# A fused decoder layer on eight cores: the sample's state units one place later in the merges, two late transposes moved into the seam, and the pooling rows loaded before the last diagonal store

## The chip, the cores and the metric

The kernel runs on the 8 cores of one Trainium2 chip. Every core runs the same program on its own share: one prompt of the batch of 8, and 16 of the 128 sample sequences. A core has five instruction streams that synchronise only by semaphores: TensorE (PE), VectorE (DVE), ScalarE (ACT), GpSimd (POOL) and SyncE (SP), which here only issues DMAs. The metric is the device time in microseconds of the slowest core.

## The reference, cut to what matters

One decoder layer is computed for a prompt (2048 rows for each core) and for a sample group (16 sequences of 8 rows for each core), both with the same weights:

```
h = RMSNorm(x)
u_pool, z_pool, z_ssd, xbc, dt, q, z_att, gates = split(h @ w_in)
y_pool = group_linear(windowed_mean(u_pool) - u_pool) * scale * silu(z_pool)
y_ssd  = RMSNorm(SSD(conv(xbc), dt) * silu(z_ssd))       # recurrent state, chunks of 128
y_att  = attention(q, memory) * silu(z_att)
merged = sum over b of sigmoid(gate_b) * (y_b @ w_b_out)
y      = RMSNorm(x + merged @ w_out)
```

For the sample, the SSD part is one chunk of 8 rows on top of a stored state. With D the part inside the chunk (the "diagonal part") and h0 the stored state, for each of four groups:

```
y_ssm = D + exp(cumsum) * (C . h0)
h_new = decay * h0 + x^T . B         # (4 groups, 8 heads, 64, 128) for each sequence
```

The state is read and written once: 64 units for each core (4 groups x 16 sequences), each unit a 128x512 fp32 tile of 256 KB.

## The kernel before, in words

The prompt is worked through in four tiles of 512 rows, t = 0 to 3. A tile has three stretches:

- the **seam**: the projection of dt, the first eight convolution chunks (`pe_conv`, n = 0 to 7), and between them the output projection of the tile before (`pe_out`), then what the scan needs first;
- 16 **slots**: the scan, the attention and the remaining input projections;
- the **merge**: gates and output projections of the three branches. The list `MERGE` has 42 entries, each a chain of 8 or 16 matmuls of 128x512. After every second entry comes a **place**, i = 0 to 20, in which each engine may run a piece of the sample's work (`pe_place`, `act_place`, `dve_place`, `pool_place`). Place i follows the entries 2i and 2i+1.

All orders are written out by hand. Each engine runs its program strictly in order, so whatever waits holds all that is behind it.

In merge 0 the places hold the sample's convolution, its diagonal part and its pooling branch. In merges 1 to 3 they hold the state units: merge 1 has 32 units (groups 0 and 1, two at a place), merges 2 and 3 have 16 each (one at a place). `units(t, i)` says which units a place has. For one unit, SP loads h0 into one of 5 buffers (9 in merge 3), ACT casts it to bf16 (`s_h0b`), POOL multiplies it by the decay (`s_h0n<-s_h0n,s_cdg`), PE makes the product x^T B from the masked B (`s_Bm`, made on POOL for four units at a time) and C . h0 (four matmuls of 128x8), DVE adds the product, and SP stores it. SP's program has store n, then load n+4 into the buffer of unit n-1, which waits for the landing of store n-1. The group loads that precede them (`s_xdg`, `s_Bg`, `s_Cg`, `s_cdg`) are issued when the buffers of the scan come free.

When a group's 16 units are through, ACT copies the sum (`s_yoT`), PE transposes it, DVE scales it, adds the diagonal part (`*_sS_rows`) and multiplies by the gate (`s_yv`, `dve_sS_gated`); PE transposes again and ACT squares and copies (`*_sS_yT`), and SP stores the result (`sys<-s_ysT`). Before the seam overwrites these buffers, ACT, DVE and POOL wait for that store in `sample_out`, after their last convolution chunk and before the first z projection, the first `cb` and the first state decay. At the seam's start they wait in `sample_done` for the last state stores.

The next tile's normalisation also runs in the merge: SP loads rows (`xt<-xp`, j = 0 to 3, two buffers), ACT squares, DVE makes the mean, POOL the root, DVE `xn`, PE transposes. The root and `xn` of j = 0 and 1 follow the entries 25 and 33; j = 2 and 3 follow from entry 38 on. In `sp_merge` the load of j = 3 stands behind the merge's last state store.

In merge 0 the pooling branch reads the rows `u` (four DMAs, `s_u<-spx`) and the history (`r_in`: two DMAs early, one, `s_pxB<-stpx`, late). The buffer of `u` lies over that of `s_xdt` and `s_xdd`, the buffer of `s_pxB` over that of `s_yd`, the diagonal part on its way to memory. The windowed sums (`pool_sL`) start at place 15, and DVE's `dve_sL_dT` there waits for them. The weights come as slabs of 1 MB in four slots, issued by POOL (`load_slabs`) when PE is done with the slot.

Of the kernel before, what the change touches and what calls it, by code (L numbers as in the profile page):

```python
# [190 lines left out]
def build():  # L191
# [1089 lines left out]
    def pe_seam(e, t):  # L1281
        new, old = t < 4, t > 0
        if new:
            for j in range(4):
                e.wait_ge(*freed("nt", t, j))
            pe_dt(e, t)

        for n in range(8 if new else 4):
            if new:
                pe_conv(e, t, n)  # L1290
                if n == 1:
                    pe_cumsum(e, t)
                if n == 3 and t == 0:
                    pe_ride(e, "BC0")
                if n in (5, 6) and t == 0:
                    pe_norm(e, "mem", n - 5)
            if old and (n < 4 if not new else 2 <= n < 6):
                pe_out(e, t - 1, n - 2 if new else n)
        if not new:
            return  # L1300
        if t == 0:
            pe_ride(e, "X0")
        for j in range(4):
            pe_z(e, t, 0, j)
        if t == 0:
            pe_ride(e, "ZS0")
            pe_mem(e)
        pe_cb(e, t, 0)
        pe_decay(e, t, 0, 0)
        pe_Bt(e, t, 0)  # L1310
        pe_decay(e, t, 0, 1)
        pe_xT(e, t, 0)
        pe_decay(e, t, 1, 0)
        pe_decay(e, t, 1, 1)

    def act_seam(e, t):
# [5 lines left out]
        for n in range(8 if new else 4):  # L1322
            if new:
                if n >= 3:
                    act_silu(e, t, n - 3)
                act_tap3(e, t, n)
                if n == 1:
                    act_cumsum(e, t)
                if n == 3 and t == 0:
                    act_ride(e, "BC0")  # L1330
                    for j in range(2):
                        act_norm(e, "mem", j)
                if n in (6, 7) and t == 0:
                    act_hT(e, "mem", n - 6, mhT, 256)
            if old and (n < 4 if not new else 3 <= n < 7):
                act_out(e, t - 1, n - 3 if new else n)
# [692 lines left out]
    def sp_out(e, t):  # L2029

        for j in range(2, 4):
            if t < 3:
                e.wait_ge(*at("xn", t + 1, j))
            e.dma(xr[j].a(0), xp_d.a((t * 512 + j * 128) * 1024, [1, 1024])).then_inc(*mark("xr%d_in" % j, t, j, by=16))
        if t < 3:
            sp_rows(e, t + 1)
        if t == 2:
            sp_sV_first(e)
        for j in range(4):
            e.wait_ge(*at("yo_p", t, j))  # L2040
            e.dma(y_p_d.a((t * 512 + j * 128) * 1024, [1, 1024]), xr[j].a(0)).then_inc(*mark("xr%d_out" % j, t, j, by=16))
# [743 lines left out]
    def sp_sL_first(e):  # L2785

        for g in range(4):
            e.wait_ge(*at("xdd%d_out" % (g % 2), g))
            e.wait_ge(*at("yd_out", g))
            e.wait_ge(*filled("syd", g))  # L2790
            e.wait_ge(*at("MT", "s", g, 1))
        for what in ("CT_out", "Btm_out", "cdN_out"):
            e.wait_ge(*at(what))
        e.wait_ge(*at("r_in", "r"))
        for g in range(4):
            e.wait_ge(*ride_out("QU%d" % g))
            e.dma(sm.u.a(g * 256, [1, 256]), spx("QU%d" % g, 256, 256)).then_inc(*mark("r_in", by=16))
        t_, n = sm.px_in[2]
        e.dma(t_.a(0), stpx_d.a(1472, [1, n * 368])).then_inc(*mark("r_in", by=16))

    def sp_sL(e, g):
        e.wait_ge(*at("r_in"))
        if g:
            e.wait_ge(*freed("sgrp", g - 1, 1))
        e.wait_ge(*ride_out("AP%d" % g))
        e.dma(sm.zp.a(0), spx("AP%d" % g, 256, 256)).then_inc(*mark("szp_in", g, by=16))

    def pool_sL(e, g):
        for half in range(2):
# [4 lines left out]
            def R(b_, a0, n):  # L2814
                t_, o = b_ if b_ is x_ else (b_, 0)
                return t_.a(o + a0, [23, 16], [1, n])
            e.wait_ge(*at("r_in"))
            e.cp(R(x_, 15, 8), sm.u.a(b8 * 128, [8, 16], [1, 8])).then_inc(*mark("phead", "s", g, half))
            e.wait_ge(*at("phead", "s", g, half))
            if b8:  # L2820
# [47 lines left out]
    def units(t, i):  # L2868

        per = len(GROUPS[t])  # L2870
        return range(FIRST[t] + i * per, FIRST[t] + (i + 1) * per) if i < 16 else range(0)

    def pe_place(e, t, i):
        if t == 0:
# [10 lines left out]
        else:  # L2885
# [4 lines left out]
                if n == 26:  # L2890
                    pe_sS_yT(e, n // 16 - 1)
            g = GROUPS[t][-1]
            if i == 17:
                pe_sS_rows(e, g)
            if i == 20:
                pe_sS_yT(e, g)

    def act_place(e, t, i):
# [15 lines left out]
        else:  # L2914
# [7 lines left out]
                if n == 27:  # L2922
                    act_sS_yT(e, n // 16 - 1)
            g = GROUPS[t][-1]
            if i == 16:
                act_sS_rows(e, g)
            if i == 20:
                act_sS_yT(e, g)

    def dve_place(e, t, i):  # L2930
# [17 lines left out]
        else:  # L2948
            for n in units(t, i):
# [2 lines left out]
                    dve_sS_rows(e, n // 16 - 1)  # L2952
                if n == 24:
                    dve_sS_gated(e, n // 16 - 1)
            if i == 17:
                dve_sS_rows(e, GROUPS[t][-1])
            if i == 20:
                dve_sS_gated(e, GROUPS[t][-1])
# [19 lines left out]
    def sp_merge(e, t):  # L2978
        if t == 0:
# [11 lines left out]
            for g in range(4):  # L2991
                sp_s_in(e, g)
                if g:
                    sp_s_yd(e, g - 1)
            sp_s_yd(e, 3)
            sp_sL_first(e)
            sp_nextnorm(e, t, 2)
# [4 lines left out]
        else:  # L3002
# [32 lines left out]
            if t < 3:  # L3035
                sp_nextnorm(e, t, 3, 4)
            sp_sS_z(e, gs[-1])
            sp_sS_yT(e, gs[-1])


    def sp_tail(e, part):
# [393 lines left out]
```

## Time and profile before

| what | value |
|---|---|
| median of 3 runs | 1707.12 us (1705.46 to 1717.01) |
| the profiled execution: its time / span of its slowest core (core 1) | 1712.89 us / 1711.4 us |
| spans of the other cores | 1691.0 to 1708.8 us |
| granted TensorE clock, mean, cores 0 to 7 | 0.924 to 0.930 |
| PE / DVE / ACT / POOL busy | 81% / 59% / 46% / 33% |
| DMA, mean | 162 GB/s; 278 MB in 76310 packets |

Busy shares are averages over stretches with different limits. In the timelines, a row's first number is the start in microseconds from the span's start; the bracket at its end is the time that the engine stood idle before the row, and what ended it. The profiled execution is 5.8 us above the median of the runs.

### The profile page before, as it was taken

To read this page: it belongs to the slowest core of one execution; us is meant where nothing else is said; L and a number is where in the kernel's file an instruction comes from. 1 tells how busy PE (TensorE), PEld (TensorE's weight loads), DVE (VectorE), ACT (ScalarE), POOL (GpSimd) and SP (SyncE) were. 2 spreads that over 40 slices of the span, in tenths; PEclk is the share of its full clock that TensorE was granted. 3 is DMA by queue.
4 is the path that set the end of the run, shared out by engine and by line. 5 is a ranking of instruction groups with operands and counts; after the bars stand their busy time and mean duration, and the time that the engine had idled before them with its cause. 6 is when DMAs were issued, how large, how long until landed. Compare 5 with 4: busy or idle time off the path is not lost.

```text
span 1711.4 us, 30021 instructions; the slowest of 8 cores (1691.0 to 1711.4 us)
## 1 busy us (share of the span) xinstructions
PE 1379.3 (81%) x9074; PEld 710.8 (42%) x9074; DVE 1012.7 (59%) x1611; ACT 795.1 (46%) x1570; POOL 566.5 (33%) x775
## 2 busy tenths in 40 slices
PE   2888989896895888776885877889986877898994
PEld 1444555442442444333343444444443433445543
DVE  4576776563675877444475755755476655863443
ACT  3665665341364665422354654642255554652221
POOL 5132344212332344643222322443212333443201
PEclk9999999998998999989998988999998988999997
DMA  8897989864689797577658785438849777237644
GB/s 175 150 175 134 156 153 150 167 203 138 177 164 143 115 143 137 168 258 261 196 140 152 131 151 99 99 106 274 267 128 183 127 137 140 52 121 263 237 164 162
DMA packets 76310, 278.00 MB, mean 162 GB/s; under 512 B 14186, under 2 KB 21482, under 8 KB 56938
## 3 DMA queue, kind: packets, MB, share of 16 engines
q0 software_dynamic: 29056, 187.51, 55.0%
q1 hardware_dynamic: 47098, 88.57, 16.1%
q8 instruction: 78, 1.28, 0.3%
q14 instruction: 78, 0.64, 0.2%
HBM read 360.76 MB, written 54.43 MB: 243 GB/s over the span
## 4 chain that ended last, share of the span: by engine, by line
PE 44%; DMA 22%; DVE 12%; issue 9%; ACT 5%; POOL 4%; SPq 1%; DVEq 1%; ACTq 0%; POOLq 0%
PE psb L106 38%; PE psb L105 5%; DMA slab<-wcat 5%; DMA s_cb<-cv 4%; DMA s_cb<-ck 4%; DVE cacc L134 3%; PE psb L109 2%; DMA ssm_s<-s_h0n 2%; DMA s_xin<-spx 2%; DMA s_h0n<-sts 2%; DVE t L124 1%; DMA xt<-xp 1%; DMA xr<-xp 1%; SPq L156 1%; DVE MT L134 1%
## 5 line engine op out<-in xcount | busy, mean ns | idle before, releaser
L106 PE MATMUL psb<-hT,slab 128*128 128x512 bf16 x2560 | 615.4, 392 | 39.8 <-DVE gtmp L134 16.9
L106 PEld LDWEIGHTS psb<-hT,slab 128*128 128x128 bf16 x2560 | 251.5, 100 | 334.1 <-issue 83.2
L134 DVE SCALAR_TENSOR_TENSOR cacc<-cext,cwT,cacc 128x512 f32<-128x512 f32 x288 | 244.2, 854 | 29.5 <-ACT cext L121 8.8
L124 POOL TENSOR_TENSOR xdd<-xdt,ecd 128x512 bf16<-128x512 bf16 x64 | 70.0, 1094 | 320.6 <-DVE xdt L124 271.5
L106 PE MATMUL psb<-slab,hT 128*128 128x512 bf16 x512 | 126.6, 396 | 37.8 <-DMA slab<-wcat 20.8
L134 DVE SCALAR_TENSOR_TENSOR MT<-E,CBm 128x512 bf16<-128x512 f32 x128 | 97.7, 776 | 83.5 <-ACT E L121 82.4
L121 ACT ACTIVATE gt<-psb 128x512 f32<-128x512 f32 x96 | 56.6, 597 | 168.3 <-PE psb L106 168.3
L121 ACT ACTIVATE cacc<-psb,cbT,cwT 128x512 f32<-128x512 f32 x96 | 74.8, 779 | 97.6 <-PE psb L106 92.0
L106 PE MATMUL psb<-ysT,slab 128*128 128x512 bf16 x512 | 118.9, 391 | 0.1
L124 DVE TENSOR_TENSOR s_h0n<-s_h0n,psb 128x512 f32<-128x512 f32 x64 | 43.5, 685 | 116.4 <-POOL s_h0n L124 66.1
L124 POOL TENSOR_TENSOR s_h0n<-s_h0n,s_cdg 128x512 f32<-128x512 f32 x64 | 69.2, 1087 | 78.9 <-ACT s_h0b L121 78.7
L106 PEld LDWEIGHTS psb<-slab,hT 128*128 128x128 bf16 x512 | 49.4, 100 | 103.4 <-issue 55.1
L156 POOL DMA_DIRECT2D slab<-wb x62 | 35.5, 574 | 160.5 <-PE psb L106 104.3
L121 ACT ACTIVATE s_h0b<-s_h0n 128x512 bf16<-128x512 f32 x64 | 39.4, 627 | 102.4 <-DMA s_h0n<-sts 69.3
L106 PE MATMUL psb<-SelR,lhsE 128*128 128x512 bf16 (+1 forms) x136 | 53.4, 399 | 40.4 <-ACT E L121 25.6
L124 DVE TENSOR_TENSOR hst<-hst,psb 128x512 f32<-128x512 f32 x64 | 43.6, 682 | 66.9 <-PE psb L106 55.0
L124 POOL TENSOR_TENSOR st<-st,mhalf 128x1 f32<-128x1 f32 x36 | 32.1, 894 | 147.6 <-DVE st L131 147.5
L124 POOL TENSOR_TENSOR hst<-hst,ecd 128x512 f32<-128x512 f32 x64 | 73.8, 1154 | 17.9 <-ACT hst_b L121 17.5
L121 ACT ACTIVATE E<-psb 128x512 f32<-128x512 f32 x128 | 75.9, 605 | 5.8 <-PE psb L106 4.1
L106 PEld LDWEIGHTS psb<-ysT,slab 128*128 128x128 bf16 x512 | 50.5, 100 | 60.5 <-issue 6.8
L106 PE MATMUL psb<-ypool,slab 128*128 128x512 bf16 x256 | 64.8, 408 | 5.4 <-DVE ypool L134 5.4
L156 POOL DMA_DIRECT2D slab<-wcat x84 | 47.4, 566 | 59.5 <-PE psb L106 41.5
(312 smaller groups left out, 2522.2 us busy)
## 6 DMA issues: line engine op xcount, KB each, us to landing
slab<-wcat POOLq DMA_DIRECT2D x84, 1024.0 KB, 13.6
slab<-wb POOLq DMA_DIRECT2D x62, 1024.0 KB, 7.5
wb<-wcat POOLq DMA_DIRECT2D x16, 1024.0 KB, 20.6
s_h0n<-sts SPq DMA_DIRECT2D x64, 256.0 KB, 6.1
ssm_s<-s_h0n SPq DMA_DIRECT2D x64, 256.0 KB, 6.0
xt<-xp SPq DMA_DIRECT2D x22, 512.0 KB, 8.5
s_cb<-ck POOLq DMA_DIRECT2D x16, 512.0 KB, 9.2
s_cb<-cv POOLq DMA_DIRECT2D x16, 512.0 KB, 9.0
```

The costliest lines, as they stand in the source:

```text
L105: return self.e.matmul(out, lhsT=lhsT, rhs=rhs, start=start, stop=stop, skip_group_check=True)
L106: return self.e.matmul(out, lhsT=lhsT, rhs=rhs, start=start, stop=stop)
L109: return Dry() if self.e is None else self.e.transpose(out, in_, ident)
L121: return self.e.activation(out=out, in_=in_, func=func, **kw)
L124: return Dry() if self.e is None else self.e.tensor_tensor(out=out, in0=in0, in1=in1, op=op)
L134: return Dry() if self.e is None else self.e.scalar_tensor_tensor(out=out, in0=in0, scalar=scalar, in1=in1, op0=op0, op1=op1)
L156: return Dry() if self.e is None else self.e.dma_start(out=out, in_=in_)
```

## The change

Four edits go together.

1. `units(t, i)` gives to place i what place i-1 had: place 0 of merges 1 to 3 has no unit and place 16 has the last ones. The steps that follow the last unit of a group (`act_sS_rows`, `pe_sS_rows`, `dve_sS_rows`) move by one place too, except `dve_sS_gated`, which stays at place 20.
2. In merges 1 and 2 the last transposes of the merge's last group, with the squares and the copies behind them (`pe_sS_yT`, `act_sS_yT`), move from place 20 into the next seam, behind chunk n = 1 and the cumulative sum. Their store moves on SP from the merge's end to behind the loads of `xr` 2 and 3 and the 12 DMAs of `sp_rows`. Merge 3 keeps them at place 20.
3. SP's load of `xr` 2 waits, as that of `xr` 3, for the last `xn`.
4. In merge 0 the four `u` loads get a function of their own, `sp_sL_u`, ahead of the last store of the diagonal part. The first two channel groups of `pool_sL` wait for `u` and for the early history alone, and `sp_sL` no longer waits for `r_in`.

```
@@ in pe_seam (act_seam the same with act_sS_yT)
                 if n == 1:
                     pe_cumsum(e, t)
+                if n == 1 and t >= 2:
+                    pe_sS_yT(e, GROUPS[t - 1][-1])
@@ in sp_out
             if t < 3:
-                e.wait_ge(*at("xn", t + 1, j))
+                e.wait_ge(*at("xn", t + 1, 3))
...
             sp_rows(e, t + 1)
+        if 1 <= t < 3:
+            sp_sS_yT(e, GROUPS[t][-1])
@@ sp_sL_first, and the new function
     def sp_sL_first(e):
 
         for g in range(4):
+            e.wait_ge(*at("yd_out", g))
+        for what in ("CT_out", "Btm_out", "cdN_out"):
+            e.wait_ge(*at(what))
+        t_, n = sm.px_in[2]
+        e.dma(t_.a(0), stpx_d.a(1472, [1, n * 368])).then_inc(*mark("r_in", by=16))
+
+    def sp_sL_u(e):
+
+        for g in range(4):
             e.wait_ge(*at("xdd%d_out" % (g % 2), g))
-            e.wait_ge(*at("yd_out", g))
             e.wait_ge(*filled("syd", g))
             e.wait_ge(*at("MT", "s", g, 1))
-        for what in ("CT_out", "Btm_out", "cdN_out"):
-            e.wait_ge(*at(what))
-        e.wait_ge(*at("r_in", "r"))
         for g in range(4):
             e.wait_ge(*ride_out("QU%d" % g))
-            e.dma(sm.u.a(g * 256, [1, 256]), spx("QU%d" % g, 256, 256)).then_inc(*mark("r_in", by=16))
-        t_, n = sm.px_in[2]
-        e.dma(t_.a(0), stpx_d.a(1472, [1, n * 368])).then_inc(*mark("r_in", by=16))
+            e.dma(sm.u.a(g * 256, [1, 256]), spx("QU%d" % g, 256, 256)).then_inc(*mark("u_in", "s", by=16))
@@ in pool_sL
-            e.wait_ge(*at("r_in"))
+            e.wait_ge(*at("u_in", "s"))
+            e.wait_ge(*(at("r_in", "r") if g < 2 else at("r_in")))
@@ in units
-        return range(FIRST[t] + i * per, FIRST[t] + (i + 1) * per) if i < 16 else range(0)
+        return range(FIRST[t] + (i - 1) * per, FIRST[t] + i * per) if 1 <= i < 17 else range(0)
@@ in pe_place (act_place: rows 16 to 17; dve_place: rows 17 to 18)
-            if i == 17:
+            if i == 18:
                 pe_sS_rows(e, g)
-            if i == 20:
+            if i == 20 and t == 3:
                 pe_sS_yT(e, g)
@@ in sp_merge
             sp_s_yd
+            sp_sL_u(e)
             sp_s_yd(e, 3)
             sp_sL_first(e)
...
-            sp_sS_yT(e, gs[-1])
+            if t == 3:
+                sp_sS_yT(e, gs[-1])
```

PE at the start of merge 2. `ypool` entries are 0 to 3, `hT` 4 and 5, `yaT` 6 and 7; a unit is the `s_xdg` row and the `s_Cg` row, and the entries 0 and 1 end with the first two rows:

```order
 L106 MATMUL psb<-ypool_80,slab_71 128x512 x8
 L109 MATMUL psb<-ident_b_44,yv_128 128x128 x8
+L106 MATMUL psb<-ypool_80,slab_71 128x512 x16
 L106 MATMUL psb<-s_xdg_233,s_Bm_223 128x512
 L105 MATMUL psb<-s_Cg_237,s_h0b_221 128x8 x4
-L106 MATMUL psb<-ypool_80,slab_71 128x512 x16
+L106 MATMUL psb<-hT_70,slab_74 128x512 x16
```

The first unit now stands behind the entries 2 and 3 rather than ahead of them, and each later unit moves likewise.

SP in merge 0, the last stores of the diagonal part (`syd`) and the loads for pooling:

```order
 L156 DMA syd<-s_yd_210 128x512
 L156 DMA sxd<-s_xdd_209 128x512
-L156 DMA syd<-s_yd_210 128x512 x2
+L156 DMA syd<-s_yd_210 128x512
 L156 DMA s_u_216<-spx 128x256 x4
+L156 DMA syd<-s_yd_210 128x512
 L156 DMA s_pxB_217<-stpx 128x1472
```

The four `u` loads have passed the last `syd` store; `s_pxB` stays behind it.

SP at the end of merge 1 and in the seam behind it (`xt_154` and `xt_155` behind `s_ydg` are the buffers of `xr` 2 and 3):

```order
 L156 DMA s_ydg_239<-spx 128x512
+L156 DMA xt_154<-xp 128x1024
+L156 DMA xt_155<-xp 128x1024
+L156 DMA SelR_62<-lhsE_63 1x32x128 x12
 L156 DMA sys<-s_ysT_242 128x512
-L156 DMA xt_154<-xp 128x1024
-L156 DMA xt_155<-xp 128x1024
-L156 DMA SelR_62<-lhsE_63 1x32x128 x12
```

The store `sys` is now behind 14 DMAs of the seam.

## Rows read from the trace of the kernel before

**Rows 1.** The page: its head line, and the chain that ended last by engine.
```profile
span 1711.4 us, 30021 instructions; the slowest of 8 cores (1691.0 to 1711.4 us)
PE 44%; DMA 22%; DVE 12%; issue 9%; ACT 5%; POOL 4%; SPq 1%; DVEq 1%; ACTq 0%; POOLq 0%
```

**Rows 2.** Timeline of SP in merge 0: start, duration, queue, line, DMA.
```profile
398.11 6.22 SPq L156 DMA_DIRECT2D syd<-s_yd  x2
407.35 1.75 SPq L156 DMA_DIRECT2D s_u<-spx  x4
409.15 0.42 SPq L156 DMA_DIRECT2D s_pxB<-stpx  x1
```

**Rows 3.** Timelines of POOL and PE in merge 0; bracket: idle before, what ended it.
```profile
414.61 0.29 POOL L137 COPY xr<-s_u 128x128 f32<-128x128 f32 x1 [17.65 <-DMA s_pxB<-stpx]
...
416.95 3.57 PE L106 MATMUL psb<-hT,slab 128*128 128x512 bf16 x8 [11.82 <-DVE gtmp L134]
```

**Rows 4.** The tile u: its four DMAs from issue to landing.
```profile
DMA to landing us min/median/max: 3.5/3.5/3.7
```

**Rows 5.** Chain of waits, in order of time: start, length, link (merges 0 and 1).
```profile
398.11 5.09 DMA syd<-s_yd
...
740.03 11.81 DMA s_h0n<-sts
...
836.60 11.01 DMA xt<-xp
```

**Rows 6.** Timeline of PE in merge 1 and at its end.
```profile
712.18 0.38 PE L106 MATMUL psb<-s_xdg,s_Bm 128*128 128x512 bf16 x1 [1.20 <-POOL s_Bm L124]
...
853.63 0.61 PE L109 MATMUL psb<-ident_b,xn 128*128 128x128 bf16 x8 [2.33 <-DVE xn L134]
...
862.40 0.59 PE L109 MATMUL psb<-ident_b,s_yv 128*128 128x128 bf16 x4 [4.27 <-DVE s_yv L124]
```

**Rows 7.** DMA issues in merge 1 (700 to 840 us): count, size, median us to landing.
```profile
s_h0n<-sts SPq DMA_DIRECT2D x32, 256.0 KB, 5.9
```

**Rows 8.** Timelines of DVE, ACT and SP in the seam behind merge 1.
```profile
863.95 0.29 DVE L124 TENSOR_TENSOR dtr<-psb,dtb_bc 128x128 f32<-128x128 f32 x1 [1.69 <-PE psb L106]
...
863.14 1.14 ACT L121 ACTIVATE s_ysT<-psb,snwT 128x128 bf16<-128x128 bf16 x4
...
871.81 0.78 ACT L121 ACTIVATE cacc<-psb,cbT,cwT 128x512 f32<-128x512 f32 x1 [1.88 <-PE psb L106]
...
897.44 0.60 ACT L121 ACTIVATE szs<-psb 128x512 f32<-128x512 f32 x1
...
873.61 7.36 SPq L156 DMA_DIRECT2D SelR<-lhsE  x12
```

**Rows 9.** The tile sys: its three stores from issue to landing.
```profile
DMA to landing us min/median/max: 6.8/7.0/7.1
```

**Rows 10.** Timeline of PE in merge 2.
```profile
1150.81 0.59 PE L106 MATMUL psb<-s_xdg,s_Bm 128*128 128x512 bf16 x1 [4.36 <-POOL s_Bm L124]
...
1151.34 5.66 PE L106 MATMUL psb<-ypool,slab 128*128 128x512 bf16 x16
...
1157.15 3.61 PE L106 MATMUL psb<-hT,slab 128*128 128x512 bf16 x16
...
1209.79 0.38 PE L106 MATMUL psb<-s_xdg,s_Bm 128*128 128x512 bf16 x1 [2.79 <-POOL s_Bm L124]
...
1210.15 5.27 PE L106 MATMUL psb<-hT,slab 128*128 128x512 bf16 x16
```

**Rows 11.** Timeline of SP at the end of merge 2.
```profile
1225.88 5.09 SPq L156 DMA_DIRECT2D xt<-xp  x2
```

**Rows 12.** Timeline of PE at the start of merge 3.
```profile
1544.75 0.59 PE L106 MATMUL psb<-s_xdg,s_Bm 128*128 128x512 bf16 x1 [5.16 <-POOL s_Bm L124]
...
1552.19 3.61 PE L106 MATMUL psb<-hT,slab 128*128 128x512 bf16 x16
```

**Rows 13.** The same place on core 0.
```profile
1531.66 0.38 PE L106 MATMUL psb<-s_xdg,s_Bm 128*128 128x512 bf16 x1 [2.25 <-POOL s_Bm L124]
```

More of the change, by code:

```diff
@@ L1328, in act_seam @@
                     act_cumsum(e, t)
+                if n == 1 and t >= 2:
+                    act_sS_yT(e, GROUPS[t - 1][-1])
                 if n == 3 and t == 0:
@@ L2816, in R @@
                 return t_.a(o + a0, [23, 16], [1, n])
-            e.wait_ge(*at("r_in"))
+            e.wait_ge(*at("u_in", "s"))
+            e.wait_ge(*(at("r_in", "r") if g < 2 else at("r_in")))
             e.cp(R(x_, 15, 8), sm.u.a(b8 * 128, [8, 16], [1, 8])).then_inc(*mark("phead", "s", g, half))
@@ L2924, in act_place @@
             g = GROUPS[t][-1]
-            if i == 16:
+            if i == 17:
                 act_sS_rows(e, g)
-            if i == 20:
+            if i == 20 and t == 3:
                 act_sS_yT(e, g)
@@ L2954, in dve_place @@
                     dve_sS_gated(e, n // 16 - 1)
-            if i == 17:
+            if i == 18:
                 dve_sS_rows(e, GROUPS[t][-1])
```

## The prediction

> **What bounds the kernel now.** I read five views, in this order. The page's chain of waits [rows 1] has PE in 44% of the span and DMA in 22%: PE sets the end wherever it isn't waiting, and what it waits for is often a transfer. So the question for every edit is which wait of PE ends earlier or later. PE's timeline over the four merges and the seams behind them shows these waits; the timelines of SP, POOL, DVE and ACT at the same places show who ends them; the chain in order of time shows the transfers in it; the other cores' timelines show whether core 1 is typical. Four kinds of wait are touched:
>
> - In merge 0 PE stands 11.82 us before entry 30, for a DVE product that is queued behind the first pooling difference; that one waits for POOL, and POOL has stood 17.65 us for `s_pxB` [rows 3].
> - The first unit of merges 1, 2 and 3 waits 1.20, 4.36 and 5.16 us for the masked B, which waits for the group's loads [rows 6, 10, 12].
> - In merge 2 a later unit waits 2.79 us for a masked B [rows 10]: POOL makes it behind the root that follows entry 25.
> - At the end of merge 1 PE waits 2.33 us for `xn`, whose rows were loaded in 11.01 us [rows 5, 6], and 4.27 us for `s_yv` [rows 6].
>
> **Edit 4, merge 0.** Before, SP issues the last two `syd` stores from 398.11 us, the second only after the first has landed (ACT reuses the buffer), then `u` at 407.35 and `s_pxB` at 409.15 [rows 2]; POOL starts at 414.61, and PE goes on 416.95 − 414.61 = 2.34 us later [rows 3]. Now `u` follows the third `syd` directly: the store's issue takes about 0.4, the four take 1.75 [rows 2], so the last goes out near 399.9. If it lands in 3.5 us, as `u` does now [rows 4], that is 403.4, PE goes on at 403.5 + 2.34 = 405.9, and the gain is 11.0, near the cap of 11.82. But those 3.5 us are of a moment when SP's earlier stores had landed; the `syd` store of 398.11 needed 5.09 [rows 5]. I take 5.1, since `u` now travels with that store: landed at 405.0, PE on at 407.5, gain **9.5**. If it takes 8, the gain is 6.5. The lower end is 6.5, the upper 11.0. The Trainium skill ("DMA: Bandwidth & Descriptors", section "Issuing engines are not separate DMA queues") says that DMAs of all issuing engines run on the same 16 DMA engines and interleave. By that rule the slower landing is the one to expect (9.5), by the landing row alone the faster (11.0).
>
> What `u` passes is the last `syd` store, which ACT can't fill before the third has landed at 403.2, so it isn't delayed. `s_pxB` goes out near 407.1 rather than 409.15 and is needed only by the third channel group, over 10 us later. The rest of merge 0 follows DVE and moves with it.
>
> **Edit 1, the starts of the merges.** A merge's first unit no longer stands ahead of entries 2 and 3, so these 16 matmuls are done while the group's loads travel.
>
> - Merge 2: PE was free at 1150.81 − 4.36 = 1146.45 and had entries 2, 3 and two units done at 1157.15 [rows 10]. Now it does 16 matmuls in about 3.5 (3.61 at full clock [rows 10]) until 1149.95, waits for B until 1150.81, and is through the unit at 1151.2. That is 5.95 earlier, less 0.3 for the second unit that is still to do: **5.6**. Of this 2.05 is clock: behind the wait the same 16 matmuls took 5.66 instead of 3.61 [rows 10].
> - Merge 3: free at 1539.59, done at 1552.19 [rows 12]. Now 3.5 for the entries and 1.8 for the sample's projection between them and the unit: 1544.9, where B is ready; with the unit 1545.2, less 0.3: **6.7**. On core 0 the wait is 2.25 only [rows 13]; there the gain is some 2.5.
> - Merge 2, behind entry 25: that unit comes after entries 26 and 27 now, and POOL has the B ready. The 2.79 go, and the slow 5.27 instead of 3.61 behind them: **4.4**. The lower end is 0, if another wait stands right behind.
> - Merge 1: two units a place, and here the stream of states sets the pace: a load takes 5.9 us in the median [rows 7], once 11.81 in the chain [rows 5], and ACT, POOL, DVE, a store and SP's wait for an older store follow in the ring of five. The first unit comes at the end of entries 2 and 3, some 1.9 us later (712.18 plus 3.5, less the 1.65 that PE stood there), and shifts the stream by that; but one place of work, 3.6 us, stands ahead of its first unit rather than behind its last. 3.6 − 1.9 = 1.7, and I take **2**. Bounds: −2 (the shift is paid, nothing returned) and +6 (places that waited have more work to do meanwhile).
>
> **What the last units now delay.** In merges 1 and 2 SP loads the last rows behind the last state store, and this unit now comes on POOL behind the root and on DVE behind `xn` of j = 1. In merge 2 both loads of rows stood behind that store or behind `xn`: issued at 1225.88 and near 1230.6 [rows 11]. Relative to entry 33 the store comes about 1.3 us later than `xn` did (one multiplication, one addition, two issues), and the first load comes nearly 6 us later, beside the second. I charge **−2.5**; bounds −1 and −6. In merge 1 one load is long there, and the late store is in the figure of 2.
>
> **Edit 2, the seam.** The 4.27 us for `s_yv` don't all come back: DVE works without pause up to `s_yv` and takes the dt product only then, with 1.69 us of waiting for PE [rows 8]. PE now has it ready, so DVE, and the cumulative sum behind it, come 1.65 us earlier in the seam behind merge 1. Behind merge 2 the same reading gives 1.2. Together **2.85**, bounds 0 and 5. ACT's 1.9 us of squares and copies (the copies are the row of 1.14) fit where it waits 1.88 behind the cumulative sum [rows 8], so nothing is late. SP: the store waits for the 12 `SelR` DMAs, which end at 881.0, and lands about 7.1 later at 888.4 [rows 8, 9]; ACT needs it at 897.44 [rows 8]. The cover is 9 us; DVE and POOL need it later still. Edit 3 moves nothing: before, SP stood longer for the store that now lies behind it.
>
> **Sum**, core 1: 9.5 + 5.6 + 6.7 + 4.4 + 2 − 2.5 + 2.85 = 28.55 us. The transfers later in the program that PE waits for are issued after PE or DVE work, so they move along. But cores wait differently (row of core 0), and the slowest core of the new program need not be the old one; I take off 2: 26.5. The profiled execution took 1712.89, so it would be 1686.4; it stood 5.8 above the median of 1707.12, and from that the same sum gives **1681 us**.
>
> **The rivals.**
>
> 1. *The moved units delay the next tile's rows.* For it: SP's load of j = 3 is in the chain now with 11.01 us [rows 5], and the last unit stands behind the root. If merge 2's starts are swallowed there (−10) and merge 1 gives −2 rather than 2 (−4), 12.5 remain: 1694.6. Against it: the load starts relative to an entry that comes 10 us earlier.
> 2. *Edit 4 doesn't do what it says:* DVE meets a second wait right behind (the root of j = 1, the gate's load behind `xt`), so merge 0 gives 2 rather than 9.5: 1688. Against it: these follow DVE's own progress.
> 3. *The stream gains:* more work of PE beside the waits of merge 1 returns 6 more, and `u` lands in 3.5 us: 26.5 + 6 + 1.5 = 34, so 1673.
> 4. *Slower, in merge 1:* POOL now issues slabs (1 MB each) ahead of state work that it used to do first, PE frees their slots earlier, and they meet the state loads. The price: a load in 11.81 [rows 5] rather than 5.9 [rows 7] is 5.9 more; if that befalls each of six rounds of the ring, it is 35 us, and 1681 + 35 = 1716. It decides from a shift of about 0.9 us for each of the 32 units, 28.5 in all. The interleaving rule of the same page of the Trainium skill speaks for this: a slab issued earlier takes its share of the 16 engines from the loads at once. Against it: the number of bytes is unchanged, and the ring already absorbs the slabs that come now.
>
> **Chances and range.** The sum 0.60, rival 1 0.15, rival 2 0.10, rival 3 0.10, slower 0.05. A measurement of this kernel can tell about 1%, 17 us, from no change: 1690 is the mark. The sum's cases lie beyond it but for a twentieth (0.57), rival 3 all (0.10), rival 2 by six tenths (0.06), rival 1 by a third (0.05): faster 0.78. Same 0.17, slower 0.05. The range takes in rival 3 and its bounds (1666) and rival 1 (1697); left out are the slower case and the tails.
>
> **What would show it.** In the profile after: PE's wait before entry 30 of merge 0 down from 11.8 to 1 to 4 us; the first unit of merges 2 and 3 with under 1 us of wait and 3.6 us for the 16 matmuls behind it; no wait of 2.8 at merge 2's fourth B; a wait for `xn` at the end of merge 2 that has grown by some 2.5; no wait for `s_yv`, and the cumulative sum about 1.5 us after PE is ready; no wait of ACT for `sys`. It would be wrong if the state loads of merge 1 landed in over 7 us in the median, if `u` landed in over 8, or if ACT stood before its first z copy.

## The result, and the profile after

The changed kernel takes 1694.07 us in the median of four runs (from 1686.24) against 1711.93 for the kernel before on the same chip. The ratio is 0.9898, with a 95% interval of 0.9866 to 0.993; it goes by the fast runs alone, which leaves out one of 1811.85 us, in which cores 0 to 3 had a granted clock of 0.78 to 0.80 instead of 0.93. The profiled execution took 1686.24 us, where the prediction had 1686.4 for it; that of before took 1712.89. The median is 13 us above the predicted 1681, and part of that is the base: 1707.12 was the median of three runs, and a fourth raised it to 1711.93. The ratio applied to 1707.12 gives 1689.7, just at the mark of 1690 that the prediction set for a gain that can be told from none; the interval of the ratio excludes no change.

The head line and the chain by engine, after (those of before are [rows 1]):

```profile
span 1684.7 us, 30018 instructions; the slowest of 8 cores (1669.5 to 1684.7 us)
PE 40%; DMA 23%; DVE 15%; issue 10%; ACT 5%; POOL 4%; SPq 1%; DVEq 1%; ACTq 0%; POOLq 0%
```

One span says little of where 27 us went, since cores start and wait differently. So I cut PE's timeline of every core at two landmarks: a merge begins with its first `psb<-ypool,slab`, and ends with the next tile's `psb<-dtw,hT`. Mean of the 8 cores in us, one profiled execution of each kernel. `scan` is from a tile's dt matmuls to its merge; `merge3+` ends with PE's first `psb<-slab,s_mT`, the output projection of the sample.

```
                   start merge0 scan1 merge1 scan2 merge2 scan3 merge3+  sum
before             302.7  143.5 253.1  157.6 277.6  115.5 276.6  157.7  1684.3
after              302.1  132.3 252.3  157.7 277.8  109.0 276.0  153.1  1660.3
after, once more   302.3  134.2 252.9  157.2 278.5  109.0 277.9  152.3  1664.3
edit 4 alone       303.2  134.2 252.8  159.6 276.2  116.7 274.3  157.8  1674.8
edit 1 alone       301.9  143.1 253.9  162.6 278.7  113.5 276.8  152.1  1682.6
edits 2, 3 alone   304.2  143.5 253.1  153.1 279.7  111.4 279.0  157.3  1681.3
edits 1, 2, 3      302.6  141.2 252.3  159.5 277.6  109.7 275.6  152.6  1671.1
```

Where the code of a stage is the same in several kernels, its mean repeats within 2 to 3.5 us. Merge 0 gave 9 to 11 us, merge 2 gave 6.5, merge 3 gave 5, merge 1 gave nothing.

**Merge 0.** Timelines of SP, POOL and PE, changed kernel, core 3 (start, duration; bracket: idle before, and what ended it), and the landing of `s_u` on the same core:

```profile
395.25 0.32 SPq L156 DMA_DIRECT2D syd<-s_yd  x1
396.22 2.59 SPq L156 DMA_DIRECT2D s_u<-spx  x4
401.34 0.33 SPq L156 DMA_DIRECT2D syd<-s_yd  x1
405.09 0.33 SPq L156 DMA_DIRECT2D s_pxB<-stpx  x1
...
404.40 0.29 POOL L137 COPY xr<-s_u 128x128 f32<-128x128 f32 x1 [10.31 <-DMA s_u<-spx]
...
406.75 3.57 PE L106 MATMUL psb<-hT,slab 128*128 128x512 bf16 x8 [4.48 <-DVE gtmp L134]
...
DMA to landing us min/median/max: 3.7/4.0/6.6
```

PE's wait is 4.48 us here and 2.1 to 2.6 on the other cores; before it was 11.82 on core 1 [rows 3] and 10.1 to 13.4 on all. POOL starts before `s_pxB` is even issued. `u` lands in 4.0 us in the median, but its slowest load, for which POOL waits too, takes 6.6, where the slowest took 3.3 on this core before and 3.7 on core 1 [rows 4]; I had taken 5.1. In the mean of the cores the slowest load of `u` takes 4.8 us, and took 3.4 before.

**The starts of merges 2 and 3.** Timeline of PE, same core:

```profile
1138.78 0.38 PE L106 MATMUL psb<-s_xdg,s_Bm 128*128 128x512 bf16 x1 [1.39 <-POOL s_Bm L124]
...
1139.14 3.61 PE L106 MATMUL psb<-hT,slab 128*128 128x512 bf16 x16
...
1194.75 0.38 PE L106 MATMUL psb<-s_xdg,s_Bm 128*128 128x512 bf16 x1 [0.72 <-POOL s_Bm L124]
...
1210.50 0.25 PE L105 MATMUL psb<-s_Cg,s_h0b 128*128 128x8 bf16 x4 [4.06 <-ACT s_h0b L121]
...
1231.32 0.61 PE L109 MATMUL psb<-ident_b,xn 128*128 128x128 bf16 x8 [0.55 <-DVE xn L134]
...
1524.09 0.38 PE L106 MATMUL psb<-s_xdg,s_Bm 128*128 128x512 bf16 x1
...
1524.41 3.61 PE L106 MATMUL psb<-hT,slab 128*128 128x512 bf16 x16
```

The waits of 4.36, 5.16 and 2.79 us [rows 10, 12: core 1] are 1.39, none and 0.72 here, and 1.8 or less on every core. In merge 2 the 16 matmuls behind the first unit take 3.61 us rather than 5.66: the granted clock is 1.00 of 2.4 GHz beside them, and was 0.63 in the row of 5.66. Before the last unit of merge 2 PE now stands 4.06 us for its state; such a wait stood on three of the eight cores before (1.81 on this one) and stands on all of them now (2.8 to 6.2).

**Merge 1.** PE's waits in merge 1, core 0 (in total, times, longest), first of before, then of after:

```profile
PE psb L105 <- ACT s_h0b L121: 26.8, 10, 6.2
PE psb L106 <- POOL s_Bm L124: 8.5, 3, 3.1
PE psb L109 <- DVE s_yv L124: 3.3, 1, 3.3
...
PE psb L109 <- ACT s_yoT L121: 1.0, 1, 1.0
```

```profile
PE psb L105 <- ACT s_h0b L121: 30.8, 11, 7.4
PE psb L109 <- ACT s_yoT L121: 6.5, 1, 6.5
...
PE psb L106 <- POOL s_Bm L124: 0.6, 1, 0.6
```

Of 8.5 us for the masked B 0.6 are left, and `s_yv` is no longer waited for: 11.2 us gone. (Besides the first unit's wait, two later ones of 2.8 and 3.1 us were among them on every core; the prediction names only the first.) But the states cost 4.0 more, and the transposes of group 0's sums, which stood 1.0 us for `s_yoT`, stand 6.5. The rows of ACT show why (core 3, after; the transposes start at 770.09):

```profile
768.83 0.63 ACT L121 ACTIVATE s_h0b<-s_h0n 128x512 bf16<-128x512 f32 x1 [5.45 <-DMA s_h0n<-sts]
769.37 0.58 ACT L121 ACTIVATE s_yoT<-psb 128x512 f32<-128x512 f32 x1
```

The copy is queued behind the cast of unit 18, and that waits for its load.

### The profile page after: what moved, and what is told of

The parts are those of the page before. It is cut to its first block, busy times and chain, and to the rows that moved or that the text cites. A ratio compares the mean times of both kernels' runs of the same rounds, so it can differ in the third digit from the quotient of the medians.

```text
span 1684.7 us, 30018 instructions; the slowest of 8 cores (1669.5 to 1684.7 us)
## 1 busy us (share of the span) xinstructions
PE 1367.4 (81%) x9074; PEld 709.6 (42%) x9074; DVE 1017.2 (60%) x1611; ACT 794.3 (47%) x1570; POOL 567.1 (34%) x775
## 4 chain that ended last, share of the span: by engine, by line
PE 40%; DMA 23%; DVE 15%; issue 10%; ACT 5%; POOL 4%; SPq 1%; DVEq 1%; ACTq 0%; POOLq 0%
PE psb L106 34%; PE psb L105 5%; DMA slab<-wcat 5%; DMA s_cb<-cv 4%; DMA s_cb<-ck 4%; DVE cacc L134 4%; DMA s_h0n<-sts 3%; DMA ssm_s<-s_h0n 2%; DMA s_xin<-spx 2%; DVE t L124 2%; PE psb L109 2%; DMA xt<-xp 1%; SPq L156 1%; DVE xdt L124 1%; DVE s_cacc L134 1%
## 5 line engine op out<-in xcount | busy, mean ns | idle before, releaser
L106 PE MATMUL psb<-SelR,lhsE 128*128 128x512 bf16 (+1 forms) x136 | 52.1, 389 | 42.3 <-ACT E L121 26.5
## 6 DMA issues: line engine op xcount, KB each, us to landing
slab<-wcat POOLq DMA_DIRECT2D x84, 1024.0 KB, 13.4
```

What stands on the lines that cost most here:

```text
L106: return self.e.matmul(out, lhsT=lhsT, rhs=rhs, start=start, stop=stop)
```

## The experiments

**Theory.** The four terms of the sum exist singly, except in merge 1, where the stream of states has the say: what a moved unit saves is paid again as a wait for states. **Rivals:** the wait for `s_yoT` alone eats the gain of merge 1; or the edits only work together; or the lengths differ by chance.

### Each edit by itself

Edit 4 alone:

```
+            sp_sL_u(e)
             sp_s_yd(e, 3)
             sp_sL_first(e)
```

> The kernel before with edit 4 alone (u rows loaded ahead of the last store of the diagonal part). Theory of the sum: merge 0 is shorter by 9.5 to 11 us, as in the changed kernel (11.2 in the mean of the cores), everything behind keeps its length; ratio to before 0.994 (1717 becomes about 1706). Rival, a second wait stands right behind the first unless the other edits are there: merge 0 gains about 2, ratio 0.999. PE's wait before entry 30 should be 2 to 5 us instead of 11.8 by the first, over 8 by the second.

Measured: ratio 0.996 (0.9941 to 0.998). Merge 0 is 9.3 us shorter, and PE's wait before entry 30 is 2.96 us on core 3. The rival (2 us) falls: no second wait stood behind the first.

Edit 1 alone:

```
-        return range(FIRST[t] + i * per, ...) if i < 16 else range(0)
+        return range(FIRST[t] + (i - 1) * per, ...) if 1 <= i < 17 else range(0)
```

> The kernel before with edit 1 alone (sample units and the rows steps a place later; the output transposes stay at place 20). Theory of the sum: merge 2 gains 5.6 + 4.4 - 2.5 = 7.5 us and merge 3 about 5, merge 1 nothing (0, where the prediction had +2), so 12 us together, ratio 0.993. Rival, the moved units delay the next tile's rows and this was hidden in the changed kernel only by the seam edit: merge 2 gains 3 or less and merge 1 loses 2 to 4, together 4 to 6 us, ratio 0.997. If the wait for the yoT copy of about 6 us in merge 1 comes from the moved units, it is here too.

Measured: ratio 0.9992 (0.9966 to 1.0019). Merge 3 gives 5.6 us, near the theory's 5, but merge 2 gives only 2.0, and merge 1 costs 5.0; there the rival was nearer (3 or less, and a loss of 2 to 4). The wait for `s_yoT` is here too: 6.7 us in the mean of the cores. PE's waits in merge 2 (means, us) show what became of the masked B's:

```
merge 2                 s_Bm  s_h0b  gtmp  xn   s_yv  hT   all waits
before                  6.9   1.8    0.2   1.4  3.4   0.0  13.8
edit 1 alone            1.7   5.5    1.5   1.8  3.0   0.0  13.6
edits 2 and 3 alone     6.7   0.5    0.2   1.8  0.0   1.4  10.7
after                   1.8   5.0    1.5   0.4  0.0   1.4  10.1
```

With edit 1 PE waits as long as without it. The 2 us are those by which rows behind a wait run faster: PE's busy time in the merge falls from 101.5 to 99.8 us, and the granted clock rises from 0.948 to 0.966.

Edits 2 and 3 alone:

```
+                if n == 1 and t >= 2:
+                    pe_sS_yT(e, GROUPS[t - 1][-1])
```

> The kernel before with edits 2 and 3 alone (transposes of the last group in the seam of the next tile, store of sys behind the SelR rows). Theory of the sum: merges 1 and 2 (measured to the first dt matmul) are shorter by the wait for s_yv, 3 to 5 us each, but the seam gives most of it back on DVE, so that 1.65 + 1.2 = 2.85 us remain, ratio 0.998. Rival A: the wait for xn takes its place and nothing remains (ratio 1.000). Rival B: it all stays, 7 us, ratio 0.996.

Measured: ratio 0.9991 (0.9962 to 1.0019). To the dt matmuls 4.5 and 4.1 us are gained; from the last transposes of `xn` to the seam's first `psb<-CT,BT` the two seams are 0.6 and 0.0 us shorter (43.0 and 43.1 before), so nearly all is given back. (With the seam's code of before, this stretch differs from it by up to 1.1 us in the runs of edits 1 and 4, so each such difference is good to about 1 us.) PE's timeline, core 1, shows to whom:

```profile
847.78 0.61 PE L109 MATMUL psb<-ident_b,xn 128*128 128x128 bf16 x8
849.76 0.95 PE L106 MATMUL psb<-dtw,hT 128*128 128x32 bf16 x32 [1.37 <-ACT hT L121]
850.56 3.61 PE L106 MATMUL psb<-hT,slab 128*128 128x512 bf16 x16
856.38 0.46 PE L106 MATMUL psb<-nav,tri_p 128*128 128x128 f32 x2 [2.21 <-DVE nav L124]
```

1.37 + 2.21 = 3.58 us take the place of the wait for `s_yv` (3.5 in the mean of the cores before). DVE is late because of a transfer: its statistics of j = 3 come at 839.45 after `4.02 <-ACT junk`, which waits for `xt`, and from there it works without a pause to `s_yv` at 851.54. So DVE starts on this work 10.3 us ahead of the dt matmuls. In the changed kernel, core 1, it starts 12.2 us ahead of them (840.27), and even has room before the dt product:

```profile
828.08 0.16 DVE L124 TENSOR_TENSOR st<-st 128x1 f32<-128x1 f32 x1 [2.58 <-ACT junk L121]
...
840.16 0.69 DVE L124 TENSOR_TENSOR s_yv<-s_yoT,s_ydg 128x512 bf16<-128x512 f32 x1
841.32 0.29 DVE L124 TENSOR_TENSOR dtr<-psb,dtb_bc 128x128 f32<-128x128 f32 x1 [0.48 <-PE psb L106]
```

There the wait for `nav` (PE's wait ahead of the cumulative sum) is 1.1 and 1.3 us in the mean, and the two seams are 2.5 and 2.0 shorter; in the second profile the wait is 1.6 and 1.9, and the seams are 2.1 and 0.9 shorter. This holds core by core. Over the 64 seams of the four profiles with the seam edit (alone, with edit 1, and the changed kernel twice) DVE leads the dt matmuls by 10.0 to 12.9 us. Where it leads by 10.0, PE waits 2.5 us for `nav`; each microsecond of lead takes one off, down to 0.9 from 11.7 on.

Edits 1, 2 and 3 together, without 4:

> The kernel before with edits 1, 2 and 3, without edit 4. Theory, the edits add up stage by stage: merge 0 as before (143.5 us, mean of the cores), merge 1 +0.5 against before (+5.0 from the units, -4.5 from the seam edit, measured singly), merge 2 -6.1, merge 3 -4, the seams +1 to +2 each; 6 to 9 us shorter than before, ratio 0.995 to 0.997. Rival, the two need each other: singly they gave ratios of 0.9992 and 0.9991, together they give 12 us or more, and the ratio is 0.993 or lower.

Measured: ratio 0.9953 (0.9931 to 0.9974); merge 2 gives 5.8 us, where the two gave 2.0 and 4.1 singly, merge 3 gives 5.1, merge 1 loses 1.9. So in the merges the edits add up. The scans don't quite: scans 2 and 3 are 0.0 and −1.0 us against before, +2.1 and +2.4 with the seam edit alone. That is the seam's gain when DVE isn't late, and the seams by themselves, measured as above, are 2.1 and 2.2 us shorter here. But part is scatter: the three stages from the start to scan 1, whose code is that of before, come out 3.2 us shorter in this run.

The changed kernel once more:

> The changed kernel once more, beside the others on one chip. Theory: the profiled execution shown before was the shortest of its runs, and its stretches between the merges were short by chance; here the mean of the cores' stage lengths sums to 1663 to 1668 us instead of 1660.2, with merge 1 at 157 to 160, and the ratio to before is 0.989 to 0.991. Rival: the stretches between the merges are short again (252, 278, 276) and the sum is 1660; then the change works there too.

Measured: 1693.11 us, ratio 0.989 (0.9868 to 0.9911), sum of the stages 1664.3, where the first profile had 1660.3: the same code repeats within 4 us, so stages and waits, not one span, carry the rest of the study.

### Merge 1: the copy, the place, the stores

The copy of the sums ahead of the cast:

```
                 if n == 17:
                     act_sS_rows(e, n // 16 - 1)
                 if n + 1 < FIRST[t + 1]:
                     act_sS_cast(e, n + 1)
```

> The changed kernel with ScalarE's copy of group 0's sums (s_yoT, at unit 17) ahead of the cast of unit 18 instead of behind it. Theory: the new wait of PE of 5.9 to 7.6 us before the transposes of s_yoT in merge 1 stands because the copy is queued behind a cast that waits for its state load; ahead of it the wait goes (under 2 us), and merge 1 is 3 to 6 us shorter than in the changed kernel, ratio to before about 0.987 (changed kernel 0.990). Rival, the stream of state loads sets merge 1's length: the wait goes, but PE stands as much longer before the next unit for s_h0b, merge 1 is shorter by 0 to 1 us, ratio 0.990.

Measured: ratio 0.991 (0.9891 to 0.9929). The wait for `s_yoT` falls to 0.2 us, and that for `s_h0b` rises from 31.7 to 35.8 (means of the cores). Merge 1 is 155.8 against 157.7, 157.2 and 159.9 in three kernels with the same merge 1. So about two thirds of the wait only changed its name, and that for `xn` rises too, from 1.0 to 2.3; the time is that of the changed kernel. The outcome lies between the theory (3 to 6 us shorter) and the rival (0 to 1), nearer the rival.

Merge 1's units at their old places:

```
+        k = i if t == 1 else i - 1
```

> The changed kernel with merge 1's sample units and rows steps at their old places (merges 2 and 3 keep the move). Theory formed from the last runs: moving the units costs 5 us in merge 1 (162.6 against 157.6, mean of the cores, edit 1 alone) and the seam edit gives 4.5 (153.1); so merge 1 is 152 to 154 us here against 157.7 in the changed kernel, its waits of PE are those of the seam edit alone (about 26 for s_h0b, 8 for the masked B, 1 for s_yoT), the other stages are unchanged, and the time is 4 to 5 us shorter, ratio to before about 0.987. Rival: the lengths of merge 1 differ by the state of the transfers, not by the place of the units; merge 1 is 156 to 159 us and the ratio that of the changed kernel, 0.990.

Measured: 1692.72 us, ratio 0.9874 (0.9834 to 0.9915); merge 1 is 155.2 us. By stages: with the seam edit, merge 1 has 153.1 and 155.2 at the old places, and 157.7, 157.2, 159.9 and 159.5 at the new ones, 4.4 us more; without it 157.6 and 159.6 against 162.6, 4.0 more. The loss is shown twice, though the ratios of single kernels can't tell 0.9874 from 0.990, and 155.2 lies between the theory's 152 to 154 and the rival's 156. By PE's waits (means, us):

```
merge 1           s_h0b  s_Bm  s_yoT   together
before            26.4   7.7   1.1     35.2
edit 1 alone      31.5   0.5   6.7     38.7
after             31.7   0.1   6.6     38.4
copy first        35.8   0.3   0.2     36.3
old places        25.7   6.9   1.4     34.0
```

The waits for the masked B (7.7) and for `s_yv` (3.5) are gone in the changed kernel, and 12.2 us stand elsewhere: 5.3 more for `s_h0b`, 5.5 more for `s_yoT`, 1.4 new for `hT`. The cover of one load shows a reason. The entries between two places last 7.07 us (32 matmuls) or 3.61 (16). Timelines of PE, core 0, before and after, from unit 15 to the transposes:

```profile
760.75 7.07 PE L106 MATMUL psb<-ysT,slab 128*128 128x512 bf16 x32
...
769.46 0.63 PE L109 MATMUL psb<-ident_f,s_yoT 128*128 128x128 f32 x4 [1.04 <-ACT s_yoT L121]
```

```profile
758.29 3.61 PE L106 MATMUL psb<-hT,slab 128*128 128x512 bf16 x16
...
769.98 1.09 PE L109 MATMUL psb<-ident_f,s_yoT 128*128 128x128 f32 x4 [6.48 <-ACT s_yoT L121]
```

Before, the pair 14, 15 and the pair 16, 17 have a long entry between them, and the load of unit 18 lands beside it. A place later a short one stands there.

The load itself is slower too. The load of unit 18 needs 3.4 to 5.3 us from issue to landing on the eight cores before (mean 4.4) and 7.5 to 9.2 after (mean 8.2). After, on every core, POOL has issued two slabs 2.2 and 1.6 us ahead of it; before, no slab is in flight beside it on seven cores. The same happens at the first store, for whose landing the load of unit 5 waits. SP and POOL, core 1, before and after, and PE's wait after:

```profile
714.98 1.33 SPq L156 DMA_DIRECT2D ssm_s<-s_h0n  x2
719.00 0.34 SPq L156 DMA_DIRECT2D s_h0n<-sts  x1
716.98 0.64 POOL L156 DMA_DIRECT2D slab<-wb  x1
```

```profile
693.40 1.97 SPq L156 DMA_DIRECT2D ssm_s<-s_h0n  x2
700.77 0.34 SPq L156 DMA_DIRECT2D s_h0n<-sts  x1
692.48 0.64 POOL L156 DMA_DIRECT2D slab<-wb  x1
...
708.09 0.25 PE L105 MATMUL psb<-s_Cg,s_h0b 128*128 128x8 bf16 x4 [6.35 <-ACT s_h0b L121]
```

Before, the slab goes out 2.0 us behind the first store, and the load follows that store after 4.02 us. After, it goes out 0.9 us ahead, since POOL now issues it behind two multiplications rather than four, and the load follows after 7.37. In the mean of the cores PE's wait at unit 5 grows from 0.8 to 6.0 us, at unit 18 (for the copy) from 1.1 to 6.6, at unit 25 from 4.3 to 7.7; at other units it shrinks. With merge 1's units at the old places the first store lands in 3.0 us and the load of unit 18 in 4.6. This is read from the traces alone: no run moved the slabs by themselves, none changed the entries, and how the 4 us divide between cover and slabs, and what makes unit 25, stays open.

Small stores in merge 1 (this kernel leaves out 127 of the 128 partitions of each state that it should store):

```
+        few = merge_of(n // 16) == 1
-        e.dma(state_at(ssm_s_d.h, n), sm.h0n[h_of(n)].a(0))
+        e.dma(bass.AP(ssm_s_d.h, n * 512, [[32768, 1], [1, 512]]) if few else ...)
```

> The changed kernel in which the 32 stores of states in merge 1 carry one of 128 partitions (2 KB instead of 256 KB); the other rows of these states are left out. Theory: in merge 1 a load of states is issued only when an older store has landed, some 6 to 7 us after it, and that chain sets PE's 31.7 us for s_h0b and the 6.6 for s_yoT; with small stores that land in about 2 to 3 us the two fall to under 15 together and merge 1 is 20 us shorter or more, near 135. Rival: the waits come from ScalarE's queue (casts behind gate copies and squares) or from the loads themselves; merge 1 stays above 150.

Measured, one run: merge 1 is 148.6 us, some 10 less than with whole stores; `s_h0b` and `s_yoT` are 21.3 and 5.5 us, together 26.8 rather than 38.3, while that for `xn` rises from 1.0 to 4.4. Theory and rival both missed: the stores' bytes are three tenths of these waits, not most of them. SP's rows tell one cause, core 1 (a load waits for the landing of the store before last):

```profile
721.64 0.89 SPq L156 DMA_DIRECT2D xt<-xp  x2
722.63 0.33 SPq L156 DMA_DIRECT2D ssm_s<-s_h0n  x1
...
723.47 0.33 SPq L156 DMA_DIRECT2D ssm_s<-s_h0n  x1
728.91 0.33 SPq L156 DMA_DIRECT2D s_h0n<-sts  x1
...
741.95 0.26 SPq L156 DMA_DIRECT2D ssm_s<-s_h0n  x1
...
742.72 0.33 SPq L156 DMA_DIRECT2D ssm_s<-s_h0n  x1
743.21 0.33 SPq L156 DMA_DIRECT2D s_h0n<-sts  x1
```

A store of 2 KB behind the rows of `xt` (1 MB) keeps the next load waiting until 6.28 us after its issue (722.63 to 728.91); one issued without them at 741.95 is no hindrance 1.26 us later. Slabs from POOL do the same: the small store issued at 749.49, behind two slabs issued from 747.77 on and with no load of SP's under way, lets the load that needs its landing go only at 754.83, 5.34 us later. What else holds the 26.8 us that are left is open.

### What stands ahead of the states

The rows of `xt` suggest an edit to another group of loads: those of the final norm's weights and of two row tiles (`fnw_bc`, `xr`, 1.5 MB), which go out in the middle of the states. In merge 2 that is just ahead of the last load of states. Behind that load, in merge 2:

```
-                if n - o == late:
+                if n - o == {1: late, 2: 11, 3: late}[t]:
                     sp_out_in(e, t)
```

> The changed kernel with merge 2's loads of the final norm's weights and of two row tiles (fnw_bc and xr, 1.5 MB) issued behind the last load of states instead of just ahead of it. Theory: the wait of PE for s_h0b at the last unit of merge 2 (4.06 us on core 3, 5.0 for the merge in the mean of the cores, 1.8 before the change) stands because this load shares the DMA engines with those; it falls to 1 to 2 and merge 2 is 2 to 4 us shorter than its 109.0, ratio to the changed kernel 0.998. Rival: the load is late because the store before it is late; wait and length stay within 1 us.

Measured: ratio 0.9894 (0.9846 to 0.9942). The wait for `s_h0b` in merge 2 falls from 5.0 to 0.9 as expected, and merge 2 is 112.0 us rather than 109.0: longer. PE and SP, core 3:

```profile
1209.89 0.24 PE L105 MATMUL psb<-s_Cg,s_h0b 128*128 128x8 bf16 x4 [1.36 <-ACT s_h0b L121]
1239.06 1.01 PE L109 MATMUL psb<-ident_b,xn 128*128 128x128 bf16 x8 [6.52 <-DVE xn L134]
...
1203.06 1.39 SPq L156 DMA_DIRECT2D xr<-xp  x2
1204.54 14.60 SPq L156 DMA_DIRECT2D ssm_s<-s_h0n  x4
1219.23 1.41 SPq L156 DMA_DIRECT2D xt<-xp  x2
```

The next rows go out behind the last store, and PE meets that wait next: 8.1 us for `xn` in the mean of the cores instead of 0.4. They are issued no later in the merge than in the changed kernel (82.7 us from its start, 84.0 there), but land 13.8 us after that instead of 9.9: the 1.5 MB now travel just ahead of them.

The same in merge 1 too (at unit 27 instead of 20), with the old places:

> The changed kernel with both of these edits, and in merge 1 too the same loads (fnw_bc and xr) behind the last load of states (at unit 27 instead of 20). Theory: merge 1 gains the 5 of the units' place and 2 to 3 more, since the pause of about 10 us between a store and the next load around these loads shrinks to 7; merge 2 gains 2 to 4; together 9 to 12 us less than the changed kernel, ratio to before 0.983 to 0.985. Rival: the loads moved behind then stand in the way of the next tile's rows, PE's wait for xn grows by what the stream gained, and the ratio is that of the other kernel with old places, 0.987.

Measured: ratio 0.9871 (0.9829 to 0.9912); merge 1 151.2, merge 2 112.0. Merge 1 behaved about as the theory said (6.5 us shorter than in the changed kernel, where it had 7 to 8), merge 2 as the rival.

Two versions that keep the first and avoid the second. In merge 1 alone:

> The changed kernel with merge 1's units at their old places and the same loads behind the last load of states in merge 1 alone; merge 2 as in the changed kernel. Theory: merge 1 is 151 us and merge 2 109.5, as each was measured apart; ratio to before 0.985. Rival: no better than old places alone, 0.987.

Measured: 1683.22 us, ratio 0.9842 (0.9818 to 0.9866); merge 1 151.9, merge 2 107.9: as the theory said, and the rival's 0.987 lies outside the interval. And at the end of SP's program of merges 1 and 2:

```
             sp_sS_z(e, gs[-1])
+            if t < 3:
+                sp_out_in(e, t)
```

> The changed kernel with merge 1's units at their old places and, in merges 1 and 2, the loads of the final norm's weights and two row tiles (fnw_bc, xr) behind everything else of the merge on SP's queue, the next tile's rows included. Theory: the load of states no longer meets them (PE's wait for s_h0b in merge 2 about 1 us instead of 5, in merge 1 about 21 instead of 26), and the next tile's rows don't stand behind them (wait for xn under 1 in merge 2, where it had grown to 8.1 when these loads stood just ahead of the rows); merge 1 is near 150, merge 2 near 105, ratio to before 0.982 to 0.984. Rival: they now collide with the loads of the rows' second half or come too late for the seam; PE waits for xn or ScalarE for xr, and the ratio is 0.987 or more.

Measured: 1682.73 us, ratio **0.9839** (0.9816 to 0.9862), against 0.989 (0.9868 to 0.9911) of the changed kernel measured beside it: better than both kernels. Merge 1 is 149.6 us; PE's waits in it, core 0, beside those of before above:

```profile
PE psb L105 <- ACT s_h0b L121: 17.4, 9, 4.8
PE psb L106 <- POOL s_Bm L124: 6.0, 3, 2.8
...
PE psb L109 <- ACT s_yoT L121: 1.0, 1, 1.0
```

Merge 2 missed the expected 105: it has 109.2, with 0.2 us for `s_h0b` and 5.9 for `xn`, which had been expected under 1. In the changed kernel the two are 5.0 and 0.4, and 5.9 and 0.0 once more. Their sums, 6.1, 5.4 and 5.9, are nearly the same: at the end of merge 2 PE waits for the last unit or for the rows behind its store.

## Why the prediction came out as it did

- **Merge 0, 9.5 us: right.** Merge 0 is 9.3 us shorter with edit 4 alone, and 11.2 and 9.3 in the two profiles of the changed kernel. PE's wait of 2.1 to 2.6 on most cores is the 2.3 that 11.82 less 9.5 leaves. The Trainium skill ("DMA: Bandwidth & Descriptors", section "Issuing engines are not separate DMA queues") has transfers interleave on the same 16 engines; by that rule the slower landing was the one to expect, and the rows agree: the slowest load of `u`, now beside the `syd` store, lands in 4.8 us in the mean of the cores (4.9 in the second profile), and took 3.4 without it.
- **Merge 1, 2 us: the first step that failed.** The move costs 4 to 4.4 us. The balance of places (3.6 − 1.9) counted PE's work ahead of the stream as if any work were as good a cover as any other. It took no account of the `s_yoT` copy that ACT has queued behind a cast, nor of the slabs that now go out ahead of the first store and of the load of unit 18, which the prediction had put off as a rival of its own. −2 was the lower bound. It shows only by stages, since the seam edit returned about the same amount.
- **Merge 2, 5.6 + 4.4 − 2.5 = 7.5 us: the second step that failed.** Edit 1 gave 2.0 alone, and 1.7 to 2.4 beside the seam edit (111.4 to 109.7 and 109.0). The waits for the masked B went nearly as worked out (1.39 stayed at the start). But the charge of 2.5 was too small and named the wrong wait: not `xn` grew but the wait for the last unit's state (1.8 to 5.0 or 5.5) and one for `gtmp` (0.2 to 1.5). With edit 1 alone the two loads of rows behind the last store are issued 1.1 us later and 3.8 us earlier in the merge than before, not 6 us late. The rival of the delayed rows had the right place all the same: where the 1.5 MB were moved behind the states, their wait fell by 4.1 us and that for `xn` rose by 7.7.
- **Start of merge 3, 6.7 on core 1 and 2.5 on core 0: right.** Core 1 gains 6.9 us and core 0 2.8 in the first profile of the changed kernel, both 5.1 in the second; the mean of the cores gains 4.6 and 5.4.
- **Rival 4, slower by slabs: seen at single transfers, not in the stream.** In the mean of the eight cores and the 32 loads of merge 1 a load lands in 5.3 us, not later than the 5.8 of before. But where the order of slab and state turned, at the first store and at the load of unit 18, the landing takes 7.3 and 8.2 us instead of 3.8 and 4.4, as the rival described. Its price was far too high: the whole merge pays 4 us, about a seventh of the 28.5 at which it would have decided.
- **The seam, 2.85 us: right in size.** 4.5 and 3.0 measured in two profiles, each good to about 1 us for either seam. The reasoning left out PE's wait of 1.37 us for the copy of `hT` that `s_yv` had covered, and that DVE's start is set by the landing of j = 3. The gain that is left depends on that landing; on its own the edit gives 0.6. The store `sys` was late nowhere, though it landed in 1.9 to 2.0 us in the first profile, not in 7.1: at least 13 us ahead of ACT's first z copy on every core.
- **The sum.** 26.5 us predicted, 26.65 between the two profiled executions, but that of after is the shortest of its four runs, 7.8 us below their median, and that of before 1.0 above its own: 17.9 and 17.1 in the medians. The terms as measured are 9.3 (merge 0), −4.2 (merge 1), 2.2 (merge 2), 5.0 (merge 3) and 3.7 (seams): 16.0. Of the 26.5 predicted, 6 are missing in merge 1 and 5 in merge 2. So one execution of each kernel agreed with the sum by luck.

## What to carry to other kernels

Where a stream of loads sets the pace, moving a consumer off one wait can hand the time to the next one: add up all of PE's waits in a merge, by what they wait for, before and after, and believe the sum. Look at what SP and POOL issue ahead of the stream's loads and stores, transfer by transfer and not by a median, and not only at the places of the consumers; and when a load is moved out of the way, find the transfer that it now stands ahead of. Measure edits that touch the same stage apart: two of these nearly cancelled in merge 1.

## What the runs showed of the hardware

- A 2 KB store behind 1 MB of loads on SP's queue held up the next load for 6.28 us after its issue, one without them for at most 1.26 us. Two slabs of 1 MB issued by POOL just ahead of such a store did it too (5.34 us). A store's own bytes mattered less in this merge: leaving out 254 of the 256 KB of every store took only 10 us off its 158.
- The first 256 KB store of merge 1 landed in 3.8 us in the mean of the cores where a slab of 1 MB was issued 2.0 us behind it, and in 7.3 us where it was issued 0.4 to 0.9 us ahead.
